# Rotation angles made ahead of the masks, and the sine and cosine tables at piece 7 of the first mixer

**Profiler page.** One profiled execution on the slowest core, in us unless ns is written; L12 is line 12 of the kernel. 1 busy time (PEld: TensorE's weight loads), 2 busy tenths in 40 slices (PEclk: granted clock), 3 DMA queues, 4 the chain that ended last, 5 costly groups with the idle time before them and its releaser, 6 DMA issues.

```text
span 1929.0 us, 27170 instructions
## 1 busy us (share of the span) xinstructions
PE 1912.3 (99%) x9176; PEld 1597.7 (83%) x9176; DVE 1347.2 (70%) x1580; ACT 1162.3 (60%) x1496; POOL 131.6 (7%) x152
## 2 busy tenths in 40 slices
PE   9999999999999999999999999999999999999998
PEld 7788888888888888888888888888888888888887
DVE  7786644544544555454658678898988889899896
ACT  7656633433433443434545567787877878787885
POOL 7200000000000000000200000010001100000101
PEclk9999999999999999999999999999999999999999
DMA  9555566666666666666665568999999999999997
GB/s 354 178 161 156 182 187 186 195 189 192 187 191 189 190 186 194 189 191 183 186 188 165 154 213 301 382 394 383 395 378 394 383 392 385 398 383 399 377 394 259
DMA packets 141589, 510.31 MB, mean 265 GB/s; under 512 B 15937, under 2 KB 15953, under 8 KB 140081
## 3 DMA queue, kind: packets, MB, share of 16 engines
q1 hardware_dynamic: 134288, 486.64, 72.5%
q0 software_dynamic: 7200, 22.39, 4.6%
HBM read 495.33 MB, written 13.64 MB: 264 GB/s over the span
## 4 chain that ended last, share of the span: by engine, by line
PE 94%; DMA 2%; DVE 2%; ACT 1%; issue 1%; POOLq 0%; SPq 0%; DVEq 0%; ACTq 0%
PE main L601 30%; PE main L603 29%; PE main L602 29%; DMA raw_pieces<-in_ffn_moe 1%; DMA raw_pieces<-in_w_in 1%; DVE w_low L1380 1%; PE transpose L937 1%; PE transpose L619 1%; ACT w_high L1038 1%; PE transpose L800 0%; PE transpose L977 0%; PE transpose L641 0%; PE transpose L920 0%; DVE xT_low L1407 0%; PE spread L663 0%
## 5 line engine op out<-in xcount | busy, mean ns | idle before, releaser
L1380 DVE TENSOR_TENSOR w_low<-raw_pieces,w_high 128x1024 fp32r<-128x1024 f32 x919 | 1093.9, 1221 | 433.2 <-ACT w_high L1038 426.8
L1038 ACT ACTIVATE w_high<-raw_pieces 128x1024 fp32r<-128x1024 f32 x919 | 948.3, 1058 | 256.8 <-DMA raw_pieces<-in_ffn_dense 125.0
L601 PE MATMUL main<-w_high,xT_high 128*128 128x512 f32 (+1 forms) x1920 | 731.8, 381 | 2.8 <-DVE w_low L1501 1.4
L603 PE MATMUL main<-w_high,xT_low 128*128 128x512 f32 (+1 forms) x1920 | 721.8, 376 | 0.0
L602 PE MATMUL main<-w_low,xT_high 128*128 128x512 f32 (+1 forms) x1920 | 720.9, 375 | 0.0
L601 PEld LDWEIGHTS main<-w_high,xT_high 128*128 128x128 f32 x1920 | 362.0, 189 | 67.0 <-issue 4.8
L603 PEld LDWEIGHTS main<-w_high,xT_low 128*128 128x128 f32 x1920 | 361.8, 188 | 66.4
L602 PEld LDWEIGHTS main<-w_low,xT_high 128*128 128x128 f32 x1920 | 362.3, 189 | 62.7
L601 PE MATMUL main<-w_high,hT_high 128*128 128x512 f32 x832 | 330.0, 397 | 2.0 <-DVE hT_low L1774 1.9
L603 PE MATMUL main<-w_high,hT_low 128*128 128x512 f32 x832 | 324.7, 390 | 0.0
L602 PE MATMUL main<-w_low,hT_high 128*128 128x512 f32 x832 | 324.2, 390 | 0.0
(11 more groups left out here) (231 smaller groups left out, 808.3 us busy)
## 6 DMA issues: line engine op xcount, KB each, us to landing
raw_pieces<-in_ffn_moe SPq DMA_DIRECT2D x528, 512.0 KB, 6.2
raw_pieces<-in_ffn_dense SPq DMA_DIRECT2D x264, 512.0 KB, 3.7
raw_pieces<-in_w_in SPq DMA_DIRECT2D x96, 512.0 KB, 3.6
raw_pieces<-in_w_out SPq DMA_DIRECT2D x32, 512.0 KB, 3.6
x_resid<-in_x SPq DMA_DIRECT2D x4, 512.0 KB, 14.4
out_x<-x_resid POOLq DMA_DIRECT2D x4, 512.0 KB, 4.7
xn_rows<-token_major POOLq DMA_DIRECT2D x2, 1024.0 KB, 5.5
token_major<-in_x_t SPq DMA_DIRECT2D x1, 1024.0 KB, 10.0
```

Of the source, the lines that this page charges most:

```text
L601: pe.matmul(out_ap, lh[ls], rh[rs], start=first, stop=False)
L603: return pe.matmul(out_ap, ll[ls], rh[rs], start=False, stop=last)
L1038: act.activation(WH[:, piece % RING, :], RAWS[:, piece % RING, :], ACT.Copy).then_inc(high_done, 1)
L1380: dve.tensor_tensor(WL[:, piece % RING, :], RAWS[:, piece % RING, :], WH[:, piece % RING, :], ALU.subtract).then_inc(low_done, 1)
```

**Old kernel.**

- time, median of 3: 1929.69 us (1925.51 to 1931.51)
- profiled execution: span 1929.0 us
- TensorE busy: 1912.3 us, 99%
- VectorE busy: 1347.2 us, 70%
- ScalarE busy: 1162.3 us, 60%
- GpSimd busy: 131.6 us, 7%
- chain that ended last: PE 94%, DMA 2%, DVE 2%, ACT 1%

**Reference program.**

```python
def rope_tables(positions):
    inv = ROPE_THETA ** (-jnp.arange(0, HEAD_DIM, 2, dtype=jnp.float32) / HEAD_DIM)
    ang = positions.astype(jnp.float32)[..., None] * inv
    cos = jnp.concatenate([jnp.cos(ang), jnp.cos(ang)], -1)[:, :, None, :]
    sin = jnp.concatenate([jnp.sin(ang), jnp.sin(ang)], -1)[:, :, None, :]
    return cos, sin

def mixer_layer(x, cos, sin, ...):
    h = rmsnorm(x, g_norm) @ w_in
    qa, ka, va, qb, kb, vb = jnp.split(h, ...)
    o_sb = stick_breaking(rmsnorm(heads(qa), q_norm_sb), rmsnorm(heads(ka), k_norm_sb), heads(va))
    qb = apply_rope(rmsnorm(heads(qb), q_norm_dil), cos, sin)
    kb = apply_rope(rmsnorm(heads(kb), k_norm_dil), cos, sin)
    o_dil = dilated_attention(qb, kb, heads(vb))      # masked by distance, strides 1, 4 and 16
    o = jnp.concatenate([rmsnorm(o_sb, g_out_sb), rmsnorm(o_dil, g_out_dil)], axis=-1)
    return x + o @ w_out
```

**Patch.** On GpSimd the call of `angles()`, with the transfers of its inputs ahead of it, now comes before `masks()`. These transfers still wait until TensorE has used two pieces. On ScalarE the sine and the cosine stand at piece 7 of the first mixer in place of piece 12, and the load that brings the table of logarithm and exponential back stands at piece 7, behind them, in place of piece 13.

```diff
@@ GpSimd
             pool.wait_ge(const_done, 1)
-            masks()
 
             pool.wait_ge(used, 2)
             pool.dma_start(INV, inv_freq.partition_broadcast(P)).then_inc(small_in, 16)
...
             angles()
+            masks()
             pool.wait_ge(tables_done, 2)
@@ ScalarE, mixer
-                        if i == 12:
+                        if i == 7:
                             act.wait_ge(rope_red, 1)
                             act.activation(SIN[:, :, :], RED, ACT.Sin).then_inc(tables_done, 1)
                             act.activation(COS[:, :, :], TURN, ACT.Sin).then_inc(tables_done, 1)
...
-                    if i == (13 if layer == 0 else T_ROOT - 1):
+                    if i == (7 if layer == 0 else T_ROOT - 1):
                         act.preload_act_table_set("natural_log_exp_and_others")
```

**Forecast.** TensorE, busy 99% of the span, was taken as the bound, so only its idle or slow time could be won: 2.15 + 1.75 = 3.9 us less, giving 1925.8 us, range 1922.0 to 1930.0.

**Outcome.** The kernel needs nearly the same time, 0.36% more.

The changed kernel takes 1936.48 us (median of 5 runs, 1934.80 to 1938.53) against 1929.31 us (5 runs, 1925.51 to 1931.51) for the kernel before: ratio 1.0036, 95% interval 1.0025 to 1.0046, so 7.2 us slower. The profiled execution of after has a span of 1932.7 us; it is the fastest of its five, so the two profiles lie nearer to each other than the medians do.

The account below looks back on a forecast made before the run.

Parts of the forecast that it names:

- ScalarE's table loads hold the second block: First mixer, pieces 12 and 13: without the loads, the second block's copy through scaling (L1430) come 1.8 to 2.1 us earlier.
- the sum's 3.9 us: Total predicted saving, all around the first head transposes of the first mixer: 2.15 + 1.75 = 3.9 us less.
- the 2.15 us of the wait: First mixer: the first head transposes' wait for VectorE's scaling of the second column block almost closes, counted as 2.15 us.
- the 1.75 us of the clock: 20 us around that wait, mean granted clock 0.91: the missing 0.09, if at half speed, costs 1.8 us, summed as 1.75.
- the pair of loads costs ScalarE 0.8 us at piece 7: Piece 7, first mixer: the loads cost 3.1 us against 2.32 us of idle time, leaving ScalarE about 0.8 us late.
- the early transfers are harmless: Angles' input transfers go out at about 14.4 in place of 28.2, after TensorE's second piece, and angles end near 31.
- the strongest way to the other side: Small transfers among first weights take some 8 us longer, ScalarE stalls at piece 7, second block copied later: 1932 us; no separate chance.
- the angles are ready in time: GpSimd's angles, needed by 35.0 for piece 7, take 10.6 us after 6.1 us to the first cast, ending near 31.
- the masks end near 54: GpSimd's masks, now behind the angles, end near 54 us, ahead of their first reader.

**Why the prediction was wrong.**

The forecast was 3.9 us less; the change cost 7.2 us. All of it turns on one chain at the start of the kernel: ScalarE copies out a finished block of head projections, VectorE takes the squares of its heads and scales them, and after the second block TensorE transposes them. VectorE and ScalarE do these steps between their conversions of pieces of weights.

The largest single cause is that GpSimd's mask operations moved from 5 to 28 us, where TensorE, once started, waited for VectorE only once (0.23 us at 17.68), to 36 to 60 us, where VectorE works on the first two blocks and sets when TensorE may transpose them. With the twelve operations of the mask loop left out of the changed kernel, 3.1 us of the loss are left (1932.47 against 1929.41 us). The same twelve operations added to the kernel before at 45 to 63 us cost 3.5 us (1932.30 against 1928.78 us). The prediction put this cost at nothing. The rest, about 3 us, comes from the small transfers and the table loads together; the transfers alone were not run.

**That ScalarE's table loads hold the second block: wrong.** This step carried the gain and failed. It said that the copy of the second block, its squares, the root and the scaling follow one another, so that they come 1.8 to 2.1 us earlier without the loads at pieces 12 and 13. With the loads moved to piece 7 and GpSimd left as it was (sine and cosine made of constants, so without the rotation), the copy did start 2.7 us earlier (52.43 in place of 55.16 us), but the squares started 0.8 us earlier (56.03 in place of 56.80), and the kernel took 1928.65 us against 1928.78. In VectorE's program six weight conversions stand between the first block's scaling and the second block's squares. They took 6.89 us there, and before the change VectorE had only 1.15 us of idle time among them. ScalarE's late copy hid behind VectorE's queue. The row that showed it was in the trace of before: the copy's second half ends near 56.4, the squares start at 56.80 as the last conversion ends. So of the sum's 3.9 us, neither the 2.15 us of the wait nor the 1.75 us of the clock could be won this way: with the loads moved the transposes still waited 2.7 us, and the clock from 60 to 80 us stayed at 0.91.

**That the pair of loads costs ScalarE 0.8 us at piece 7: right alone, wrong in the change.** Alone the loads delayed the next conversion, that of piece 14, by 0.5 us (37.89 against 37.35 us) and the first block's copy by 0.4 us (41.28 against 40.84). The prediction took the 2.32 us of idle time in front of piece 14 from the trace of before, and 3.1 us for the pair, which the rows of before make 3.0; in the changed kernel it was 3.1. In the changed kernel that idle time was gone. With GpSimd's order changed and the loads left at piece 12, ScalarE converted piece 14 at 38.36 us after a wait of 0.21 us, and it had waited 2.18 us in front of piece 8, where before the change it did not wait. The two delays stack: piece 14 was converted at 41.74 us in the changed kernel, 4.4 us late, where GpSimd's order alone made it 1.0 us late.

**That the early transfers are harmless, or else the strongest way to the other side: half right.** The rival said that these transfers take some 8 us longer and that ScalarE then stalls for the angles. They were not slow: from their first issue to GpSimd's first operation on them took 6.5 us in place of 6.1, and ScalarE did not wait for the angles. What they slowed was the weights. One issue on SyncE near 18.5 us grew from 2.35 to 5.54 us, and without the early transfers it took 2.36 us. The second block was copied 2.15 us late (57.31 against 55.16), as that rival had it, which put the time at 1932 us. But leaving the transfers out of the changed kernel saved only 2.9 us of the 7.2 (1933.64 against 1929.41 us left 4.2), and putting the loads back saved 2.5 us (1934.13 against 1929.41). Neither saving is clear of noise: the intervals of these ratios, 1.0016 to 1.0035 and 1.0015 to 1.0034, overlap the change's 1.0025 to 1.0046; that without the mask loop, 1.0003 to 1.0023, does not. With the 4.1 us that the mask loop's absence saved, the three come to more than 7.2 us, so no exact split can be given. One reason shows in the rows: with GpSimd's order changed alone, all six conversions ran beside the masks and took 10.28 us; in the changed kernel VectorE came to them later, the masks ended at 59.8 us in their midst, and they took 8.02 us. In that trace 4.4 of the 6.46 us by which the scaling is late arise ahead of piece 14's conversion, from transfers and loads, and 2.0 behind it.

**That the angles are ready in time and the masks end near 54, ahead of their first reader: right by luck, and the wrong question.** The angles ended at 36.0 us in place of 31, since their operations took 14.9 us in place of 10.6. That missed the 35.0 us that the prediction asked for; it did no harm because ScalarE itself was late, with the sine at 39.9. The masks ended at 59.8, still ahead of their first reader. What was left out is what GpSimd does to VectorE while it runs. The six conversions take 6.89 us with GpSimd idle, 8.02 us in the changed kernel, 9.15 without the early transfers, 9.77 with mask work added to the kernel before, and 10.28 with GpSimd's order changed alone. The two slow each other: in the changed kernel one operation of the mask loop (L482) took 1.18 us at 40.22, where VectorE was idle, and 2.21 us at 46.98, beside the squares of the first block.

The Trainium skill has a rule for this on its page "SBUF — State Buffer", section "SBUF: two separate sides": VectorE and GpSimd share a port pair that is an exclusive lock. A VectorE operation in a 2-port mode, or one with two SBUF inputs beside a GpSimd operation that reads SBUF, contends with GpSimd for it; whichever starts first keeps the pair for its whole length, and the other blocks. The traces agree as far as they go: the conversion, which subtracts one SBUF tile from another, grew, while the reduction over one tile (L1421) took 1.22 us in every run, beside the masks too. A small operation over one tile (L1385) grew from 0.18 to 0.85 us; whether it ran in such a mode, no run shows.

**The clock: the mechanism held, on the losing side.** The prediction counted 1.8 us for time at half speed behind the wait (1.75 in its sum). Behind the wait of 2.15 us the stretch from 60 to 80 us had a mean granted clock of 0.91, and in the changed kernel, with waits of 2.2 and 5.95 us, the stretches from 40 to 60 and 60 to 80 had 0.91 and 0.83, so there was more time at the lower of TensorE's two levels (1.2 in place of 2.4 GHz). Part of it cost nothing: the clock fell during the long wait (0.50 from 67 to 73 us, with the transposes from 70.22). And the length of the wait does not settle it: in the run that first moved the table loads alone, a wait of 2.8 us left the clock at 1.00 from 60 to 80 us.

**What to carry to other kernels.**

Before a stall is taken off one engine, count what the next engine of the chain still has in its own program ahead of the step: its idle time there, here 1.15 us, bounds what can be won. GpSimd at 7% busy is not free: its operations should lie where TensorE does not wait for VectorE's next step, and moving them is a change to VectorE's schedule. And before idle time is filled, ask whether the change itself moves whatever made it.

**What the runs showed of the hardware that I had not expected.**

A block of mask work on GpSimd stretched six VectorE subtractions of 128 x 1024 from 6.89 to as much as 10.28 us. In the kernel before, where the masks run at the start, it is the making of the low parts of x that shows it: a pair took 1.88 us beside them (from 22.57 us on) and 0.87 us in the changed kernel (from 13.23 us on), where GpSimd waited.

Small transfers cost the weight stream far more than their size. The five carry 0.23 MB in 160 packets. This is the rate of all transfers from 16 to 36 us in the kernel before, in slices of 0.5 us:

```profile
GB/s 393 393 410 418 418 426 426 393 393 393 418 410 414 381 385 406 406 422 393 377 430 401 377 365 414 393 389 426 385 393 389 397 406 361 346 352 213 320 402 426
```

And this is the same stretch of the kernel after:

```profile
GB/s 426 418 402 410 410 365 226 230 239 172 139 213 246 303 402 402 397 406 418 434 360 397 422 385 401 397 410 389 397 385 418 401 377 397 422 389 393 418 410 418
```

Issued at 14.6 us they hold the rate between 139 and 303 GB/s for 4 us; issued at 28.2 us, in the kernel before, they show as a shorter dip near 34 us. With the early transfers left out, the rate stayed between 392 and 426 GB/s from 16 to 26 us. Why the earlier place is so much dearer was not tried.
